# RWKV-7 scan: reordered opening, four raw score groups on VectorE, even pieces of the inverse, paced transfers, increments of the state as products over two heads

## What was changed

- The opening's order: the raw score groups 10 to 15 no longer stand in one block but in pairs between the turns and the first products, on other accumulator banks; VectorE copies groups 12 to 15 (`raw_v`), ScalarE keeps the others.
- The pieces of the second half's inverse are distributed otherwise (`LATE`): 22 pieces and 4 outputs instead of 20 and 4; the last two outputs fall in the eighth step.
- The four transfers of `xtok2` follow steps one by one instead of going out together, and the gate's two loads and the output projection's wait for later steps.
- `value_h` and `answer_h` are one product over both heads of a pair: 128 partitions, with the left operand block-diagonal. For that `KV` grows to five columns of CH with zeros beside the keys, and B is copied to a new block-diagonal `Bd`. GpSimd fills the zeros.

```diff
@@ -211,10 +211,9 @@
         KB_BEFORE = (0, 0, 0, 1, 3, 3, 4, 4)
 
 
-        W3 = 3 * CH
-        W3 = 3 * CH
-        KV = [at(f"KV{k}", o, [P, QUAD, 4 * CH]) for k, o in enumerate((W_HI, W_LO + 8192, W_HI + 5120, W_LO + 13312))]
-        TiT = [at(f"TiT{k}", o, [P, QUAD, CH]) for k, o in enumerate((W_HI + 4096, W_LO + 12288))]
+        K2 = slice(3 * CH, 5 * CH)
+        KV = [at(f"KV{k}", o, [P, QUAD, 5 * CH]) for k, o in enumerate((W_HI, W_LO + 8192, W_HI + 5120, W_LO + 13312))]
+        TiT = [at(f"TiT{k}", W_HI + 14336 + 1024 * k, [P, QUAD, CH]) for k in range(2)]
         NB = HALF * QUAD
         inv_t = at("inv_t", W_RAW, [P, BL, BL])
         inv_p = [at("inv_p0", HIDL, [P, 256]), at("inv_p1", W_RAW + 12288, [P, 256])]
@@ -224,7 +223,8 @@
         NL = [at("NL0", XX, [P, NB, P]), at("NL1", W_LO + 18432, [P, NB, P])]
         REST = W_LO + 43008
         Xc = at("Xc", REST, [P, QUAD, CH])
-        assert REST + 4096 <= XX
+        Bd = [at(f"Bd{k}", REST + 1024 + 2048 * k, [P, QUAD, 2 * CH]) for k in range(2)]
+        assert REST + 5120 <= XX
         Hs = [at(f"Hs{k}", W_HI + 10240 + 2048 * k, [P, 2, 2, CH]) for k in range(2)]
         Zs = [at(f"Zs{k}", HIDH + 1024 * k, [P, 2, CH]) for k in range(2)]
         Us = [at(f"Us{k}", HIDL + 1024 * k, [P, 2, CH]) for k in range(2)]
...
@@ -332,7 +332,7 @@
 
         def score_bank(q):
 
-            return 4 + q % 2 if q < HALF else (2 if q // 2 % 2 else 4) + q % 2
+            return (4, 4, 4, 4, 4, 2, 0, 2)[q // 2] + q % 2
 
         def batch(b):
 
@@ -341,8 +341,7 @@
 
         def b_rows(q, h):
 
-            n0 = QUAD * (q % HALF)
-            return NL[q // HALF][ROWS[h], n0:n0 + QUAD, 0:CH]
+            return Bd[q % 2][ROWS[h], :, ROWS[h]]
 
         def b_turned(q, h):
 
@@ -465,12 +464,18 @@
             for k in range(2):
                 sp.wait_ge(s.y_mm[k], HALF)
             for t in range(TT):
+                if t:
+                    sp.wait_ge(s.y_mm[1], HALF + t)
                 sp.dma_start(xtok2[:, t, :], x[0, t * P:(t + 1) * P, :]).then_inc(s.x2_in, 16)
             sp.wait_ge(s.inv_d, 4)
             sp.wait_ge(s.t5_mm, HALF)
             sp.wait_ge(s.tdg, HALF)
             slot_free(N_G2)
-            load(N_G2, 0, [(r0[:, 0:1024], rwkv_g2[0][0:128, :]), (r0[:, 1024:2048], rwkv_g2[0][32:160, :])])
+            sp.wait_ge(s.y_mm[1], HALF + 4)
+            load(N_G2, 0, [(r0[:, 0:1024], rwkv_g2[0][0:128, :])])
+            sp.wait_ge(s.y_mm[1], HALF + 5)
+            load(N_G2, 0, [(r0[:, 1024:2048], rwkv_g2[0][32:160, :])])
+            sp.wait_ge(s.y_mm[1], HALF + 6)
             square(rwkv_w_rkvo[0, 3], N_WO)
             mlp(0, L_MLP[0])
             up(0, L_MLP[0] + 32)
@@ -552,6 +557,10 @@
             link = Link(pool, s.pool_link)
 
             pool.wait_ge(s.pe_step, 8 * N_G2)
+            for k in range(4):
+                pool.memset(KV[k][:, :, K2], 0.0).then_inc(s.k_zero, 1)
+            for k in range(2):
+                pool.memset(Bd[k][:, :, :], 0.0).then_inc(s.k_zero, 1)
             pool.tensor_copy(Xc[:, :, BL:CH], cst[:, None, C_QUAR:C_QUAR + BL].to_broadcast([P, QUAD, BL])).then_inc(s.x_unit, 1)
 
             def even_blocks(q):
@@ -570,7 +579,9 @@
 
             def mask_answers(q):
 
-                pool.wait_ge(s.nl_raw, q + 1)
+                pool.wait_ge(s.nl_raw, min(q, HALF + 3) + 1)
+                if q >= HALF + 4:
+                    pool.wait_ge(s.raw_v, q - HALF - 3)
                 lrb = NL[q // HALF][:, QUAD * (q % HALF):QUAD * (q % HALF + 1), CH:P]
                 pool.tensor_tensor(lrb, lrb, tri_r, ALU.mult).then_inc(s.nl_mask, 1)
 
@@ -755,8 +766,10 @@
                     if HALF <= q < HALF + 2:
                         pe.wait_ge(s.nl_raw, HALF)
                     if q == HALF + 2:
+                        pe.wait_ge(s.dense_a, 34)
+                    if q == HALF + 4:
                         pe.wait_ge(s.dense_a, 36)
-                    if q >= HALF + 4:
+                    if q >= HALF + 6:
                         pe.wait_ge(s.nl_raw, q - 3)
                     for u in range(QUAD):
                         for r in (slice(0, HD), slice(HD, P)):
@@ -819,11 +832,11 @@
                     pe.wait_ge(s.nl_raw, HALF)
                     pe.wait_ge(s.dense_a, 36)
                 for i in range(2):
-                    pe.transpose(pb[F1][:, 2 * i * P:(2 * i + 1) * P], St[:, K_, c + i, t], ident)
+                    pe.transpose(pb[F1][:, (2 * i + 1) * P:(2 * i + 2) * P], St[:, K_, c + i, t], ident)
                 if b == 0:
                     pe.wait_ge(s.cen_in, 16)
                 for i in range(2):
-                    ins = mm(pb[F1][:, (2 * i + 1) * P:(2 * i + 2) * P], St[:, V_, c + i, t], centre[:, :], start=True, stop=True)
+                    ins = mm(pb[F1][:, 2 * i * P:(2 * i + 1) * P], St[:, V_, c + i, t], centre[:, :], start=True, stop=True)
                 ins.then_inc(s.kv_mm, 1)
 
             def k_score(q, u):
@@ -847,7 +860,7 @@
                 if q:
                     pe.wait_ge(s.bt_ev, q)
                 else:
-                    pe.wait_ge(s.nl_raw, NQ)
+                    pe.wait_ge(s.nl_raw, HALF + 1)
                 for u in range(QUAD):
                     ins = pe.transpose(pb[FB][:, u * P:(u + 1) * P], St[:, A_, c0 + u, t], ident)
                 ins.then_inc(s.bt_mm, 1)
@@ -860,7 +873,7 @@
                     if q:
                         pe.wait_ge(s.tt_ev, q)
                     else:
-                        pe.wait_ge(s.nl_raw, NQ)
+                        pe.wait_ge(s.nl_raw, HALF + 2)
                 for h in range(2):
                     r = ROWS[h]
                     ins = mm(pb[FI][ROWS[h], u * BL:(u + 1) * BL], NL[hf][r, n0 + u, 0:CH], inv_d[hf][r, n0 + u, :],
@@ -906,10 +919,12 @@
                     pe.wait_ge(s.ll_ev, k + 1)
                     if k:
                         pe.wait_ge(s.u_ev[x], k)
+                    else:
+                        pe.wait_ge(s.raw_v, x + 1)
                 kv = KV[k % 4]
                 for h in range(2):
                     u, r = 2 * x + i, SWAP[h]
-                    ins = mm(z_part(x, i, ROWS[h]), kv[r, u, 0:CH], kv[r, u, W3:W3 + CH], start=i == 0, stop=False,
+                    ins = mm(z_part(x, i, ROWS[h]), kv[r, u, 0:CH], kv[r, u, 2 * CH:3 * CH], start=i == 0, stop=False,
                              skip_group_check=True)
                 if i:
                     ins.then_inc(s.vz[x], 1)
@@ -918,10 +933,12 @@
 
                 if i == 0 and k:
                     pe.wait_ge(s.y_ev[x], k)
+                elif i == 0:
+                    pe.wait_ge(s.raw_v, x + 3)
                 kv = KV[k % 4]
                 for h in range(2):
                     u, r = 2 * x + i, SWAP[h]
-                    ins = mm(y_part(x, i, ROWS[h]), kv[r, u, W3:W3 + CH], kv[r, u, 2 * CH:W3], start=i == 0, stop=False,
+                    ins = mm(y_part(x, i, ROWS[h]), kv[r, u, 2 * CH:3 * CH], kv[r, u, CH:2 * CH], start=i == 0, stop=False,
                              skip_group_check=True)
                 if i and k % HALF == HALF - 1:
                     ins.then_inc(s.vb[x], 1)
@@ -929,11 +946,9 @@
             def value_h(x, k, i):
 
                 if k % HALF < HALF - 1:
-                    kv = KV[k % 4]
-                    for h in range(2):
-                        u, r = 2 * x + i, SWAP[h]
-                        ins = mm(h_part(x, i, ROWS[h]), kv[r, u, CH:2 * CH], kv[r, u, W3:W3 + CH], start=False, stop=False,
-                                 skip_group_check=True)
+                    kv, u = KV[k % 4], 2 * x + i
+                    ins = mm(h_part(x, i, slice(0, P)), kv[:, u, K2], kv[:, u, 2 * CH:3 * CH], start=False, stop=False,
+                             skip_group_check=True)
                     if i:
                         ins.then_inc(s.vb[x], 1)
 
@@ -994,11 +1009,8 @@
             def answer_h(x, k, i):
 
                 if k % HALF < HALF - 1:
-                    n = QUAD * (k % HALF) + 2 * x + i
-                    for h in range(2):
-                        r = ROWS[h]
-                        ins = mm(h_part(x, i, r), NL[k // HALF][r, n, 0:CH], Us[x][r, i, :], start=False, stop=True,
-                                 skip_group_check=True)
+                    ins = mm(h_part(x, i, slice(0, P)), Bd[k % 2][:, 2 * x + i, :], Us[x][:, i, :], start=False, stop=True,
+                             skip_group_check=True)
                     if i:
                         ins.then_inc(s.y_mm[x], 1)
 
@@ -1006,15 +1018,16 @@
 
                 mm(pb[bank][:, 0:n], ident, cst[:, 0:n], start=True, stop=True)
 
-            for q in range(10, NQ):
-                b_score(q)()
+            two_scores(10)()
             kv_turn(0)
             for u in range(QUAD):
                 k_score(0, u)
+            two_scores(12)()
             b_turn(0)
-            kv_turn(1)
             for u in range(QUAD):
                 lower_times(0, u)
```

(40 more changed lines are left out.)

## What the kernel has to compute

```python
def step(S, inp):
    r_t, w_t, k_t, v_t, a_t, b_t = inp
    Sa = jnp.einsum('bhvk,bhk->bhv', S, a_t)
    S = S * w_t[:, :, None, :] + Sa[..., None] * b_t[:, :, None, :] + v_t[..., None] * k_t[:, :, None, :]
    y = jnp.einsum('bhvk,bhk->bhv', S, r_t)
    return S, y

S0 = jnp.zeros((Bn, H, N, N), jnp.float32)
_, y = lax.scan(step, S0, (tm(r), tm(w), tm(k), tm(v), tm(a), tm(b)))
```

## Where the time went without the edit

| | before |
|---|---|
| median of 3 (range) | 1442.89 us (1441.17 to 1444.55) |
| profiled execution, its time / its span | 1442.76 / 1441.0 us |
| TensorE busy | 1376.4 us, 96% |
| VectorE busy | 723.8 us, 50% |
| ScalarE busy | 618.8 us, 43% |
| GpSimd busy | 538.6 us, 37% |
| granted TensorE clock, mean | 0.995 |

### Profiler output for the unedited kernel

The page is one execution under the profiler, slowest core; times in us unless marked ns, Lnnn a source line. Parts: engine busy times, 40 slices in busy tenths (PEclk is TensorE's granted clock), DMA queues, the critical chain, the costliest instruction groups (busy, mean ns, idle before and its releaser), DMA issues.

```text
span 1441.0 us, 23198 instructions
## 1 busy us (share of the span) xinstructions
PE 1376.4 (96%) x9043; PEld 1151.4 (80%) x9043; DVE 723.8 (50%) x1118; ACT 618.8 (43%) x924; POOL 538.6 (37%) x307
## 2 busy tenths in 40 slices
PE   6999998889999999999999999999999999999998
PEld 4777787775888888888888787766888888888887
DVE  6899988567463301433168453287563301342163
ACT  7886536454433211333264432486432312332252
POOL 3110012215444453444442343346434443445342
PEclk9999999999999999999999999999999999999999
DMA  6222100301332333223232422200222333233321
GB/s 201 73 73 88 59 1 4 126 4 59 95 105 93 117 102 117 88 87 117 87 125 89 147 88 88 88 1 31 88 88 88 117 116 103 88 104 101 105 99 59
DMA packets 119902, 126.45 MB, mean 88 GB/s; under 512 B 6268, under 2 KB 114556, under 8 KB 119816
## 3 DMA queue, kind: packets, MB, share of 16 engines
q1 hardware_dynamic: 119120, 123.99, 26.4%
q10 hardware_dynamic: 376, 0.61, 0.2%
q0 software_dynamic: 320, 0.66, 0.2%
HBM read 123.12 MB, written 2.12 MB: 87 GB/s over the span
## 4 chain that ended last, share of the span: by engine, by line
PE 69%; DVE 9%; issue 5%; ACT 5%; POOL 1%; ACTq 0%; POOLq 0%; DVEq 0%
PE pb L633 19%; PE pb L635 19%; PE pb L634 19%; DVE xl L2479 3%; ACT whi L1484 2%; PE pb L1357 1%; PE pb L1325 1%; POOL wlo L528 1%; PE pb L1327 1%; PE pb L1326 1%; PE pb L763 1%; PE pb L1384 1%; PE pb L1366 1%; DVE X L2471 1%; ACT xh L1495 1%
## 5 line engine op out<-in xcount | busy, mean ns | idle before, releaser
L525 POOL TENSOR_TENSOR wlo<-wraw,whi 128x1024 fp32r<-128x1024 f32 x94 | 224.7, 2390 | 619.9 <-ACT whi L1484 488.5
L633 PE MATMUL pb<-xh,whi 128*128 128x512 f32 x1088 | 419.2, 385 | 6.4 <-DVE xl L2129 2.7
L634 PE MATMUL pb<-xl,whi 128*128 128x512 f32 x1088 | 412.4, 379 | 0.0
L635 PE MATMUL pb<-xh,wlo 128*128 128x512 f32 x1088 | 412.4, 379 | 0.0
L1484 ACT ACTIVATE whi<-wraw 128x2048 fp32r<-128x2048 f32 x108 | 206.3, 1910 | 255.6 <-PE pb L635 252.5
L633 PEld LDWEIGHTS pb<-xh,whi 128*128 128x128 f32 x1088 | 205.5, 189 | 58.7 <-issue 16.2
L528 POOL TENSOR_TENSOR wlo<-wraw,whi 128x1024 fp32r<-128x1024 f32 x94 | 230.7, 2454 | 0.0
L635 PEld LDWEIGHTS pb<-xh,wlo 128*128 128x128 f32 x1088 | 205.6, 189 | 29.1
L634 PEld LDWEIGHTS pb<-xl,whi 128*128 128x128 f32 x1088 | 205.6, 189 | 28.4 <-issue 1.0
L633 PE MATMUL pb<-hid_h,whi 128*128 128x512 f32 x512 | 194.3, 380 | 0.0
L634 PE MATMUL pb<-hid_l,whi 128*128 128x512 f32 x512 | 194.0, 379 | 0.0
(11 more groups left out here) (324 smaller groups left out, 1790.0 us busy)
## 6 DMA issues: line engine op xcount, KB each, us to landing
wraw<-in_mlp_w_dram SPq DMA_DIRECT2D x128, 512.0 KB, 4.3
wraw<-in_rwkv_w_rkvo_dram SPq DMA_DIRECT2D x32, 512.0 KB, 4.3
wraw<-in_ple_w_gate_dram SPq DMA_DIRECT2D x16, 512.0 KB, 4.4
xtok<-in_x_dram SPq DMA_DIRECT2D x8, 512.0 KB, 6.3
wraw<-in_diff_w_q_dram SPq DMA_DIRECT2D x8, 512.0 KB, 3.9
wraw<-in_w_k_shared_dram SPq DMA_DIRECT2D x8, 512.0 KB, 4.3
wraw<-in_w_v_shared_dram SPq DMA_DIRECT2D x8, 512.0 KB, 4.2
wraw<-in_diff_w_o_dram SPq DMA_DIRECT2D x8, 512.0 KB, 3.9
```

Of the source, the lines that this page charges most:

```text
L525: pool.tensor_tensor(wlo[:, par, front], wraw[:, par, front], whi[:, par, front].bitcast(F32), ALU.subtract)
L633: mm(o, wh, ah, start=first, stop=False)
L634: mm(o, wh, al, start=False, stop=False)
L635: return mm(o, wl, ah, start=False, stop=last)
```

## On the chip

The kernel now needs 1.3% more time.

The kernel after takes 1460.17 us (median of 4, 1459.37 to 1464.0) against 1442.03 us for the kernel before, run beside it: ratio 1.0131, 95% interval 1.011 to 1.0153. It is 18 us slower.

What follows compares the result with a forecast made beforehand. The prediction took TensorE to bound quiet late scan steps, VectorE and its hand-overs early ones. Terms -1.0 - 1.3 - 2.8 + 2.0 = -3.1 us, about -3.9 with shorter steps, gave 1439 us, range 1433 to 1445.

Steps and rivals of the forecast that it cites:

- the price of a whole-array instruction: Increment products in each scan step: full-width instructions estimated at 0.06 us with 64 columns, from 0.135 us with 128.
- closer to even: The other half of a scan step's increments: the change to whole-array products was claimed to cost little there; no size given.
- The sum: Increments in the scan: whole-array products were to cost 0.2 us a step over 14 steps, partly hidden, 2.0 us more.
- Partly hidden under VectorE: Scan steps: part of the increments' extra 0.2 us a step was to vanish behind VectorE's work, leaving 2.0 us.
- The rival in the prediction: Scan increments: weight loads bind whole-array products, 2.2 us a step against 0.9, half of 14 us hidden; 1445 us; slower 0.14.
- The opening: Start of the scan: pushing the last score groups between turns and products was to gain 1.0 us of TensorE idling.
- Pacing the transfers: Scan from 274 to 289.7 us: spreading the transfers was to remove 2.8 us of TensorE idling.
- The 1.3 us for the new split of the inverse: Scan steps: two output pieces move from seventh to eighth step and single pieces leave crowded steps, gaining 1.3 us.
- the 0.8 us: Scan steps: an extra gain because a shorter step lets both halves follow sooner, taking -3.1 to about -3.9 us.
- late steps are bound by TensorE: Quiet late scan steps: TensorE was taken as the limit, busy 10.30 of 10.90 us from 296 to 306.9 us.
- the mis-priced term: Whole-array increment products in the scan: forecast to cost 2.0 us more over 14 steps.

## Review

### Why the prediction was wrong

**The main cause.** The kernel became 18.1 us slower because each product of the state's increment, from two 64x64 products to one on the whole 128x128 array, got dearer. With that alone taken back the kernel took 1434.4 us, against 1460.2 with it and 1442 for the kernel before. So the whole-array products cost 25.7 us, and all the rest gained some 8.

**The step that failed: the price of a whole-array instruction.** The prediction took full-width instructions with 128 moving columns, 0.135 us apart, and estimated 0.06 us for those with 64 columns, as if the pace went with the columns that stream. The trace of the kernel after has 0.115 us for each further one in a run, and 0.13 for each run; the 0.135 had a share of the run's own cost in it, as a run of six such instructions in the kernel before held TensorE 0.82 us, which is 6 x 0.115 + 0.13. With half of the moving columns a late step changed by 0.13 us (8.08 against 8.21 us); with half of the weights' columns by 0.85 us (7.36), and the kernel took 1448.3 us. So the columns of the weights set the pace of these float32 products, and not those that stream; the trace's weight loads got 53 ns shorter with half of the columns (about 190 to 137 ns), as the instructions' distance did. The Trainium skill, in "TensorE: Matmul & The Clock Gate", section "LDWEIGHTS (loading the stationary operand)", gives a load as the columns over 1.2, in ns; by that I estimate 107 ns for 128 columns and 53 for 64. The trace agrees, with 115 ns an instruction and 53 ns less with half the columns, though a load's whole duration in it is longer.

**What it left out: the breaks.** The 64x64 products of the kernel before interleave over four places of the array: 32 instructions in 0.53 us, 0.017 each. The prediction counted this for the 16 that go away (0.27 us), but not that the remaining ones lose their partners, nor that each change between the two kinds costs time. In the kernel after, the stretch with the same answers and value products and the 8 whole-array instructions in the place of those 16 takes 1.82 us. The prediction also took the other half of a step's increments as "closer to even": its 8 whole-array instructions stand in three runs that hold TensorE 0.36, 0.37 and 0.59 us, 1.3 us in all. Moving the whole-array products into three runs a step instead of five, nothing else changed, gave 9.7 us back (1450.4 us), 0.33 us in a late step for each of the two breaks. The Trainium skill says under "Key Properties" in "TensorEngine Tiling (Array Packing)" that changing the tiling mode, not just the tile, drains TensorE; the runs fit it, with 0.13 us for a run itself and the rest at the small products beside it, four of which took 0.26 us between two runs.

**The sum.** The prediction had 0.2 us a step and 2.0 us in all for the increments. Measured, a late step is 2.3 us longer than with one product a head (47.51 us for six steps against 33.61). At 0.115 us 16 instructions cost 1.8 us where 32 cost 0.5, so width is about 1.3 us of it, and the five runs are the other 1.0: 0.66 the two that the regrouping took away, 0.35 the three that it left. Over the 14 steps with increments it is 21.9 us, of the 23.4 by which the two profiled executions differ.

**"Partly hidden under VectorE" held only for a small part.** In the early steps TensorE, not VectorE, became the bound: from 247.16 to 261.44 us it is busy 13.71 us of 14.28 where it was 11.24. Five early steps took 40.68 us against 33.64 with one product a head, 1.4 us each. But one of these five with one product a head (8.60 us) ran at a granted clock of 0.80, right after TensorE had been busy only 0.61 of 2.16 us, and the kernel after had 1.00 all through the scan. The other four took 32.42 against 25.04 us, 1.8 us each, so no more than 0.5 of 2.3 was hidden.

**The rival in the prediction** was the larger part of this mechanism: whole-array products bound by their weight loads, 14 us more, half hidden, 1445 us. Its arithmetic falls short of its own numbers: 2.2 less 0.9 us a step is 18 us over 14 steps and not 14, which with half hidden gives 1447 us, outside the range; and by the prediction's own 0.27 us for 16 small instructions the 0.9 should have been 0.54, which makes 23 us. Beside that it knew no breaks and hid too much; its chance, 0.14 for any slowdown, was far too low for a term that hung on an unmeasured duration.

**The other terms.** The opening gained 1.9 us (the group of products that each step has once starts for the second time at 218.62 us instead of 220.49), where 1.0 was forecast; the reordering was not taken back alone. Pacing the transfers gained 4.1 us (1438.5 us with them together, 1434.4 with them paced), where 2.8 was forecast. Part of the difference is the clock, which the prediction had not counted: with the transfers together TensorE stood still for 2.88 us, and for some 5.5 us behind that its granted clock was 0.50; the step after the pause took 8.01 us instead of 5.77 though TensorE was busy 7.71 of them. With pacing it was 1.00. The 1.3 us for the new split of the inverse isn't seen: with one product a head, seven steps (224.91 to 272.04 us) take 47.13 us, and the same seven of the kernel before (226.81 to 273.10 us) 46.29. One of the seven ran at a granted clock of 0.80 in each, not the same one, and the split was not tried alone, so its worth stays open. So does the 0.8 us that the prediction added because a shorter step lets both halves follow sooner, and some 2 of the 8 us gained are not told apart. That late steps are bound by TensorE was right, and is what made the mis-priced term so expensive: every step pays it.

### What to carry to other kernels

Two 64x64 float32 products in different places of TensorE's array are not half-used hardware: interleaved with others of their kind they ran at 0.017 us an instruction here, and a block-diagonal product over the whole array cost 0.115 us an instruction plus its break. Before merging products as small as these, count columns of weights, not instructions or moving columns, and look at what stands beside them; if whole-array products are needed, put them in one run. Large transfers that nothing waits for are worth spreading over the steps: here that gained 4.1 us.

### What the runs showed of the hardware

- A whole-array float32 product with 64 moving columns is no cheaper than the weights' 128 columns allow: 0.115 us an instruction. With half the moving columns a step of 16 got 0.13 us shorter, with half the weights' columns 0.85 us.
- A run of whole-array products among 64x64 ones cost 0.13 us beside its instructions, and more at the small products next to it: with two runs fewer a late step got 0.66 us shorter.
- Under a burst of transfers at 390 GB/s TensorE stood still for 2.88 us, and its granted clock, 1.00 until then, fell within that pause and was 0.50 (1.2 GHz) for some 5.5 us behind it. Why TensorE pauses isn't settled; the profile names no releaser. Such a pause, of 2.06 us, stands in the kernel before too, and in the kernel with one product a head and paced transfers none longer than 0.6 us within the scan that the profile gives no releaser for.
- With the moving columns halved and part of the increments left out, the granted clock fell to 0.57 over 20 us though TensorE was busy 19.69 of them. It began to fall after a step in which TensorE was busy 6.96 of 7.75 us; the kernel after was busy 7.00 of 7.80 us in the same step and stayed at 1.00. No run tells why.
